# Column groups in turn at the end of a feed-forward, and its norm beside products, in an eight-core decoder step

**Trace summary.** The page is one execution under the profiler, slowest core; times in us unless marked ns, Lnnn a source line. Parts: engine busy times, 40 slices in busy tenths (PEclk is TensorE's granted clock), DMA queues, the critical chain, the costliest instruction groups (busy, mean ns, idle before and its releaser), DMA issues.

```text
span 988.9 us, 13925 instructions; the slowest of 8 cores (984.7 to 988.9 us)
## 1 busy us (share of the span) xinstructions
PE 885.6 (90%) x5592; PEld 824.9 (83%) x5592; DVE 588.1 (59%) x908; ACT 287.6 (29%) x434; POOL 388.5 (39%) x222
## 2 busy tenths in 40 slices
PE   5589999999999999999997976999999859888892
PEld 1179999999999999999997955999765859777891
DVE  2488958485857668595224659620044368777672
ACT  3152212122122121221212135421063235555531
POOL 0175545363543544444424117531030223545540
PEclk9789999999999999999999997899999779999897
DMA  8947627374746554252522111670057344666602
GB/s 265 326 153 234 213 83 229 107 232 120 224 131 203 145 167 160 96 192 86 108 85 85 44 43 42 152 192 23 1 174 136 108 170 140 224 214 206 197 2 21
DMA packets 57885, 141.74 MB, mean 143 GB/s; under 512 B 23029, under 2 KB 26885, under 8 KB 56070
## 3 DMA queue, kind: packets, MB, share of 16 engines
q1 hardware_dynamic: 57820, 140.84, 47.3%
HBM read 139.40 MB, written 8.69 MB: 150 GB/s over the span
## 4 chain that ended last, share of the span: by engine, by line
PE 67%; DVE 17%; ACT 6%; issue 5%; DMA 3%; SPq 1%; ACTq 0%; POOL 0%; DVEq 0%
PE psum L464 16%; PE psum L466 16%; PE psum L465 16%; ACT Whi L448 4%; PE psum L470 4%; DMA ADA<-in_w_ada_first 3%; DVE HF L555 2%; DVE GF L1378 2%; DVE JUNK L516 2%; PE psum L854 2%; DVE JUNK L519 2%; PE psum L687 2%; PE psum L471 2%; DVE Y L528 1%; PE psum L1471 1%
## 5 line engine op out<-in xcount | busy, mean ns | idle before, releaser
L455 POOL TENSOR_TENSOR Wlo<-RAW,Whi 128x1024 fp32r<-128x1024 f32 (+1 forms) x93 | 243.3, 2634 | 263.0 <-ACT Whi L448 263.0
L464 PE MATMUL psum<-H,Whi 128*128 128x352 f32 x784 | 254.8, 325 | 10.2 <-POOL H L581 6.1
L465 PE MATMUL psum<-H,Whi 128*128 128x352 f32 x784 | 254.0, 324 | 0.0
L466 PE MATMUL psum<-H,Wlo 128*128 128x352 f32 x784 | 253.9, 324 | 0.0
L448 ACT ACTIVATE Whi<-RAW 128x1024 fp32r<-128x1024 f32 x110 | 111.1, 1046 | 189.2 <-PE psum L466 118.3
L464 PEld LDWEIGHTS psum<-H,Whi 128*128 128x128 f32 x784 | 148.9, 190 | 11.6 <-issue 6.2
L470 PE MATMUL psum<-H,Whi 128*128 128x260 f32 x480 | 124.7, 356 | 29.4 <-DVE GU L1372 13.8
L465 PEld LDWEIGHTS psum<-H,Whi 128*128 128x128 f32 x784 | 148.9, 190 | 0.0
L466 PEld LDWEIGHTS psum<-H,Wlo 128*128 128x128 f32 x784 | 148.8, 190 | 0.0
L470 PEld LDWEIGHTS psum<-H,Whi 128*128 128x128 f32 x480 | 96.8, 202 | 33.3 <-DVE GU L1372 16.0
L660 DVE SCALAR_TENSOR_TENSOR Y<-psum,G,Y 128x352 f32<-128x352 f32 x176 | 101.5, 581 | 34.8 <-PE psum L466 34.8
(11 more groups left out here) (200 smaller groups left out, 1198.3 us busy)
## 6 DMA issues: line engine op xcount, KB each, us to landing
ADAT<-in_w_ada_t SPq DMA_DIRECT2D x56, 512.0 KB, 5.5
RAW<-in_ffn_wg SPq DMA_DIRECT2D x29, 512.0 KB, 5.2
RAW<-in_ffn_wu SPq DMA_DIRECT2D x29, 512.0 KB, 6.9
RAW<-in_ffn_wd SPq DMA_DIRECT2D x25, 512.0 KB, 6.1
ADA<-in_w_ada_first SPq DMA_DIRECT2D x8, 1024.0 KB, 21.9
RAWG<-in_ffn_wg SPq DMA_DIRECT2D x9, 512.0 KB, 5.0
RAWH<-in_ffn_wu SPq DMA_DIRECT2D x9, 512.0 KB, 4.7
rows_a<-lines_a SPq DMA_DIRECT2D x32, 138.8 KB, 6.0
```

The costliest lines, as they stand in the source:

```text
L455: eng.tensor_tensor(Wlo[q % RINGS][:, 0:n], RAW[raw_slot(q)][:, 0:n], Whi[q % RINGS][:, 0:n].bitcast(F32), ALU.subtract).then_inc(split_by ...
L464: pe.matmul(out, whi, xhi, start=first, stop=False)
L465: pe.matmul(out, whi, xlo, start=False, stop=False)
L466: return pe.matmul(out, wlo, xhi, start=False, stop=last)
```

**Starting point.**

| what | us |
|---|---|
| median of 3 runs | 994.39 (992.73 to 995.79) |
| profiled execution, span of the slowest core | 988.9 |
| TensorE busy in it | 885.6 (90%) |
| VectorE busy | 588.1 (59%) |
| ScalarE busy | 287.6 (29%) |
| GpSimd busy | 388.5 (39%) |
| spans of the 8 cores | 984.7 to 988.9 |
| mean granted TensorE clock of the cores | 0.950 to 0.956 |

**Task.**

```python
def swiglu(h, wg, wu, wd):
    return (jax.nn.silu(h @ wg) * (h @ wu)) @ wd
...
        mod = (jax.nn.silu(c) @ w_ada[l] + b_ada[l]).reshape(c.shape[0], 9, 1, D_MODEL)
        h = x * (1 + mod[:, 1]) + mod[:, 0]
        x = layer_norm(ALPHA * x + 0.5 * mod[:, 2] * swiglu(h, ffn1_wg[l], ffn1_wu[l], ffn1_wd[l]),
                       ln_g[l, 0], ln_b[l, 0])
        h = x * (1 + mod[:, 4]) + mod[:, 3]
        out, k_a, v_a, k_b, v_b = mixer(l, h)
...
def mixer_prompt(h, w_in, w_out, sinks, rel_bias):
    qa, ka, va, qb, kb, vb = split_proj(h, w_in)
```

**Change tried.** The last two chunks of the first feed-forward are worked by column group: up steps of the last chunk and both down steps for group 0, then the same for group 1. The mean of group 0 is summed between the gate and up products of group 1's first up step, its variance ahead of group 1's down steps; the mean of group 1 follows the first query tile and its variance the sixth. Both last down chunks' weights must be held at once, so the last two pieces get two further slots in the place of buffers that are free by then. Keys are projected for all five tiles of group 0 and then for group 1. The steps that make the attention's input are fused: scale and reciprocal root in one VectorE operation, the shift on ScalarE, in place in Y. Three query weight pieces have their low part made by VectorE, the key and bias tiles change places with each other in memory, and the bias loads for B are issued once the down steps are done, after six query pieces instead of before the last four down pieces.

```diff
+LAST_DOWN = PIECE_AT["ffn1_wd", FT - 2]
+def ring_slot(q):
+    return RINGS + q - LAST_DOWN if 0 <= q - LAST_DOWN < 2 else q % RINGS
+def ring_before(q):
+    return max((p for p in range(q) if ring_slot(p) == ring_slot(q)), default=None)
...
+        Whi += [arena.at(f"WhiL{i}", [P, D], F32R, at["ADAT"] + 8192 * i) for i in range(2)]
+        Wlo += [arena.at(f"WloL{i}", [P, D], F32R, at["ADAT"] + 8192 * i + 4096) for i in range(2)]
+        assert at["CB"] == at["ADAT"] + 12288
...
+            if q in (LAST_DOWN, LAST_DOWN + 1):
+                act.wait_ge(ada_used, NADA)
...
+        def rstd_dve(dve, g):
+            dve.wait_ge(ln_std, g + 1)
+            dve.reciprocal(RSTD[g][:, :], RSTD[g][:, :]).then_inc(ln_rstd, 1)
+            dve.wait_ge(ln_rstd, g + 1)
+        def query_input_dve(dve):
+            own = slice(P, P + 1)
+            dve.wait_ge(yq_raw, 1)
+            prep_step(dve, dve.tensor_tensor(xS[:, :, :], YQ[:, :, own], RSTD[0][:, own].unsqueeze(1).to_broadcast([P, KT, 1]), ALU.mult))
+            prep_step(dve, dve.tensor_tensor(xS[:, :, :], xS[:, :, :], A9[1][:, :, 1:2], ALU.mult))
+            prep_step(dve, dve.tensor_tensor(xS[:, :, :], xS[:, :, :], B9[1][:, :, 1:2], ALU.add))
+            dve.tensor_tensor(Y[:, :, own], xS[:, :, :], B9[1][:, :, 0:1], ALU.subtract)
+        def scale_tile_dve(dve, g, k):
+            for a, b in [(0, P), (P + 1, TG)] if g == 0 else [(0, TG)]:
+                cols = slice(g * TG + a, g * TG + b)
+                last = dve.scalar_tensor_tensor(Y[:, k, cols], Y[:, k, cols], A9[1][:, k, 0:1], RSTD[g][:, a:b], ALU.mult, ALU.mult)
+            last.then_inc(h_scaled, 1)
+        def tile_act(act, g, k):
+            act.wait_ge(h_scaled, KT * g + k + 1)
+            act.activation(Y[:, k, group(g)], Y[:, k, group(g)], ACT.Identity, bias=B9[1][:, k, 0:1]).then_inc(h_full_act, 1)
+            act.wait_ge(h_full_act, KT * g + k + 1)
+            act.activation(H[:, k, 0, group(g)], Y[:, k, group(g)], ACT.Copy).then_inc(h_hi, 1)
+        def tile_lo(pool, g, k):
+            pool.wait_ge(h_hi, h_at(1, g, k))
+            pool.tensor_tensor(H[:, k, 1, group(g)], Y[:, k, group(g)], H[:, k, 0, group(g)].bitcast(F32),
+                               ALU.subtract).then_inc(h_lo, 1)
...
         def unit(c, j, g):
-            return 4 * c + 2 * j + g
-        def up_pe(pe, c, j):
+            return 4 * c + (2 * j + g if c < CH - 1 else 2 * g + j)
...
+        def down_at(c, g):
+            return 2 * c + g if c < CH - 2 else 2 * (CH - 2) + 2 * g + c - (CH - 2)
+        def down_bank(v):
+            return bank[4 + (v % 4 if v < 2 * KT * (CH - 1) else v % 3)]
+        def up_pe(pe, c, j, groups=(0, 1), between=None):
             f = 2 * c + j
-            for g in range(2):
+            for g in groups:
...
-        def down_pe(pe, c, norm=False):
-            for g in range(2):
+        def down_pe(pe, c, groups=(0, 1)):
+            for g in groups:
                 pe.wait_ge(g_lo, unit(c, 1, g) + 1)
                 for d in range(KT):
-                    v = 2 * KT * c + KT * g + d
-                    out = bank[4 + v % 4][:, 0:TG]
-                    need(pe, y_evac, v - 3)
+                    v = KT * down_at(c, g) + d
+                    out = down_bank(v)[:, 0:TG]
+                    need(pe, y_evac, v - 3 if v < 2 * KT * (CH - 1) else v - 2)
...
-                    if norm and g == 1 and d == 2:
-                        mean_pe(pe, 0)
...
-        def down_dve(dve, c, g, norm=False):
-            for d in range(KT):
-                v = 2 * KT * c + KT * g + d
+        def down_dve(dve, c, g, tiles=range(KT)):
+            for d in tiles:
+                v = KT * down_at(c, g) + d
                 dve.wait_ge(down_done, v + 1)
-                b = bank[4 + v % 4]
+                b = down_bank(v)
...
-                if norm and d == 3:
-                    center_dve(dve, 0)
...
+        BOTH = (0, 1)
         FFN1_STEPS = []
-        for c in range(-1, CH):
-            if c + 1 < CH:
-                FFN1_STEPS += [("up", c + 1, j) for j in range(2)]
+        for c in range(-1, CH - 2):
+            FFN1_STEPS += [("up", c + 1, j, BOTH) for j in range(2)]
             if c >= 0:
-                FFN1_STEPS.append(("down", c, 0))
+                FFN1_STEPS.append(("down", c, 0, BOTH))
+        FFN1_LAST = len(FFN1_STEPS)
+        FFN1_STEPS += [("up", CH - 1, j, (0,)) for j in range(2)]
...
+            for q in range(last_ffn1 - 4, last_ffn1 + 6):
+                fetch(sp, q)
             sp.wait_ge(lines_spread, 16 * 64)
-            sp.wait_ge(ada_used, NADA)
+            sp.wait_ge(down_done, 2 * KT * CH)
             for s in range(4):
...
-            for q in range(last_ffn1 - 4, last_ffn1 + 13):
+            for q in range(last_ffn1 + 6, last_ffn1 + 13):
                 fetch(sp, q)
             sp.wait_ge(h_lo, h_at(1, 1, KT - 1))
-            sp.wait_ge(ln_var, 2)
             sp.dma_start(KM[:, :], bass.AP(io["const_mask"].tensor, 0, [[0, P], [1, T]])).then_inc(km_in, 16)
             sp.wait_ge(h_scaled, 2 * KT)
...
-            input_lo(pool, 1, 0)
+                if i <= FFN1_LAST:
+                    split_lo(pool, q)
+                    split_lo(pool, q + 1)
+                    q += 2
+            for j in range(2):
+                g_lo_pool(pool, unit(CH - 1, j, 1))
             for i in range(2):
                 split_lo(pool, q)
                 q += 1
-            input_lo(pool, 1, 1)
-            for i in range(12):
+            for k in range(KT):
+                tile_lo(pool, 0, k)
+            for i in range(6):
+                split_lo(pool, q)
+                q += 1
+            for k in range(KT):
+                tile_lo(pool, 1, k)
+                if k < 4:
+                    split_lo(pool, q)
+                    q += 1
+            while q < PIECE_AT["w_va", 3] + 1:
                 split_lo(pool, q)
                 q += 1
...
-                if kind == "down" and c == CH - 1:
-                    load_sqrt(act)
-                    square_act(act, 0)
-                split_hi(act, q)
-                split_hi(act, q + 1)
-                q += 2
-            std_act(act, 0)
-            square_act(act, 1)
-            input_hi(act, 1, 0)
-            std_act(act, 1)
+                if i <= FFN1_LAST:
+                    split_hi(act, q)
+                    split_hi(act, q + 1)
+                    q += 2
+            square_act(act, 0)
+            act.activation(YQ[:, :, :], Y[:, :, 0:NQ], ACT.Copy).then_inc(yq_raw, 1)
+            for j in range(2):
+                silu_act(act, unit(CH - 1, j, 1))
+                g_hi_act(act, unit(CH - 1, j, 1))
+            load_sqrt(act)
             for i in range(2):
                 split_hi(act, q)
                 q += 1
-            input_hi(act, 1, 1)
+            std_act(act, 0)
+            for k in range(KT):
+                tile_act(act, 0, k)
             for i in range(6):
                 split_hi(act, q)
                 q += 1
-            for t in range(5):
-                for g in range(2):
-                    act.wait_ge(k_done, 2 * t + g + 1)
-                    if t == 0 and g == 0:
-                        act.wait_ge(yq_set, 1)
-                    act.activation(KTILE[:, t, group(g)], bank[(2 * t + g) % 4][:, 0:TG], ACT.Copy).then_inc(k_evac, 1)
+            square_act(act, 1)
+            for i in range(2):
                 split_hi(act, q)
                 q += 1
+            std_act(act, 1)
+            for k in range(KT):
+                tile_act(act, 1, k)
+                if k in (3, 5):
+                    split_hi(act, q)
+                    q += 1
             split_hi(act, q)
             q += 1
+            split_hi(act, q)
+            q += 1
+            for g in range(2):
+                for t in range(5):
+                    act.wait_ge(k_done, 5 * g + t + 1)
+                    act.activation(KTILE[:, t, group(g)], bank[(5 * g + t) % 4][:, 0:TG], ACT.Copy).then_inc(k_evac, 1)
+                    if g and t < 4:
+                        split_hi(act, q)
+                        q += 1
...
-                    down_dve(dve, c, 0)
-                    if c == CH - 1:
-                        sample_dve(dve)
-                    down_dve(dve, c, 1, c == CH - 1)
-            center_dve(dve, 1)
-            input_dve(dve, 1, 0)
-            input_dve(dve, 1, 1)
+                    for g in groups:
+                        down_dve(dve, c, g)
+            for c in range(CH - 2, CH):
+                down_dve(dve, c, 0)
+            sample_dve(dve)
+            center_dve(dve, 0)
+            for j in range(2):
+                gf_dve(dve, unit(CH - 1, j, 1))
+            down_dve(dve, CH - 2, 1, range(2))
+            rstd_dve(dve, 0)
+            query_input_dve(dve)
+            for d in range(2, KT):
+                down_dve(dve, CH - 2, 1, (d,))
+                scale_tile_dve(dve, 0, d - 2)
```

(133 more changed lines are left out.)

41 lines of the change are left out of this document (20 added, 21 removed).

**Forecast.** TensorE was taken to set the pace until the first feed-forward ends, then a serial chain through the first norm. 994.4 - 21.7 us won + 5 us given back = 977.7, forecast as 978 us, range 971 to 986.

**Outcome.** New time over old: 1.0102, so slower.

The changed kernel takes 1003.25 us (median of 4 runs, 1000.77 to 1006.48) against 993.56 us before on the same chip: a ratio of 1.0102, 95% interval 1.007 to 1.0134. It is slower by about 1%, where 978 us was forecast.

What follows compares the result with a forecast made beforehand.

Steps and rivals of the forecast that it cites:

- The rival, that the order of columns itself made the kernel slower: Follow-ups' theory 2, with no chance given: the column order costs through VectorE and GpSimd interference, sums between products, keys by group.
- TensorE's 86 us between the last up step and the fifth query tile hold about 30 us unfed, and the new order can recover most of it.: Last up step to fifth query tile: 86.1 us, 56.4 us TensorE's work, about 29.7 us unfed or slow-clocked; 21.7 to win.
- VectorE's preparation of the modulation vectors stays and costs 8 us.: Before the first down tile: preparation remains, about 6 us stall plus 2 us at lower clock, 8 off the 29.7 us.
- 5 us for slow scalings and for the bias loads that may make weights late.: Second group's down steps and seventh query tile: slow VectorE work and bias loads for B together give back 5 us.
- Nothing behind the keys changes.: After the key products: unstated assumption; the forecast's sum has no term for later stages.
- The strongest way to the other side: weights 10 us late behind the bias loads, and a lower clock in each gap, 997 us.: Norm through queries: also all scalings and reciprocals slowed by GpSimd; over 22 us given back, 997 us; slower had 0.03.

**Why the prediction was wrong.**

The prediction forecast 978 us, 971 to 986; the kernel took 1003.25 us. The main cause of the outcome is the order of issue behind the faster part, in three places. First, 32 bias loads stand ahead of the seventh query tile's weights in the one load queue: with them moved behind the query and key weights and nothing else, the kernel went from 1.0102 to 0.9962 of the time before, 14 us. Second, the first value weight piece is fetched behind eight bias loads, and its split on ScalarE blocks the eviction of the key tiles: fetched first, with the other two places repaired, it gave some 8 us (0.989 to 0.981 of the kernel before, by the longest of cores 0 to 3; no interval). Third, two fewer weight splits before the end of attention hold back a fetch and, behind it, the stores that VectorE waits for: two more splits alone gave 6.5 us, and two fewer in the kernel before cost that kernel 7.6 us. Together some 28 us were lost. With all three repaired the change as a whole is worth 1.9%, some 18 us (969.6 beside 988.0 us), and 18 won less 28 lost is the 10 us by which the changed kernel was slower. The rival, that the order of columns itself made the kernel slower, is ruled out: the order stays in every repair, and with the places repaired the kernel is faster than before. How the 18 us divide between that order and the fused input steps that came with it was not measured.

Step by step:

- *TensorE's 86 us between the last up step and the fifth query tile hold about 30 us unfed, and the new order can recover most of it.* Right in mechanism: the first query tile was copied 36 us earlier. The size shows only once the queues let it through: the kernel with all three repairs runs at 0.981, where 978 of 994.4 us, the forecast, is 0.9835. That the two lie so close is in part luck, as the next term was some 6 us too large.
- *VectorE's preparation of the modulation vectors stays and costs 8 us.* It stayed, far smaller: 6 us of stall and 2 us of lower clock were counted, and TensorE waited 1.9 us there (6.2 in the kernel before) with the granted clock at 1.00. The last gated product and the preparation took 8.8 us in the kernel before (533.90 to 542.74 us) and 4.6 us after (520.24 to 524.81). Before, two of its small operations took 2.3 us each, beside two weight splits of GpSimd of 4.7 us together; after, GpSimd had only 0.94 us of work there. The Trainium skill, "SBUF — State Buffer", section "Who interferes with whom", says that a VectorE instruction with two inputs in SBUF contends with a GpSimd instruction that reads SBUF, and that the shared ports are an exclusive lock. The trace agrees: each slowed operation lasted about as long as one split.
- *5 us for slow scalings and for the bias loads that may make weights late.* This is the step that failed. The scalings and the reciprocal used up the 5 us alone: the second group's down steps took 20.0 us in core 3 (561.8 to 581.8 us), where 96 products at 0.156 us are 15.0. The bias loads cost 14 us on top. The prediction named their place and counted a small delay; the sum to make was the queue's own. 32 loads at about 0.5 us to issue are 16.4 us from the end of the down steps at 582.1 us, and the seventh tile's weights, issued at 599.1 us, could be split only at 605.3 us; TensorE had finished the sixth tile at 598.9 us. TensorE then stood for 12.6 us and ScalarE waited 22 us, and the second norm's square stood behind the late split in ScalarE's program, the eviction of the fourth query tile behind it in VectorE's.
- *Nothing behind the keys changes.* Unsaid in the prediction, and wrong: it followed the path through norm, queries and keys and did not count the weight splits of ScalarE through to the stores. That is 6.5 us, a term put at nothing. Nor did it follow the value piece, whose place in the queue had not changed at all: before, ScalarE waited 5.7 us for it and TensorE for no key eviction; with the keys earlier and their evictions behind its split, it cost some 8 us.
- *The strongest way to the other side: weights 10 us late behind the bias loads, and a lower clock in each gap, 997 us.* In part this is what happened: the weights behind the bias loads kept ScalarE waiting 22 us and TensorE 12.6 us, and the granted clock was 0.65 and 0.74 in the two gaps. The value piece and the late stores, 14.5 us together, were not in it. A chance of 0.03 was far too low for a way that had been named with its mechanism.

The trace of the kernel before already has the queue's sum. The same 32 bias loads took 15.6 us to issue there (core 3), ahead of the last four down pieces:

```profile
472.87 15.57 SPq L1047 DMA_DIRECT2D BIASB<-rows_b  x32
```

The Trainium skill, "DMA: Bandwidth & Descriptors", section "Anatomy of one DMA — SWDGE (gpsimd) path", says that DMA engines do not wait on semaphores, as any such wait happens on the issuing sequencer before dispatch. By that rule a load or store behind a fetch that waits for a buffer is not issued before that wait ends. The trace agrees for SyncE's queue, with stores issued at 795 to 797 us right behind a fetch at 792.7 us that waited for a split.

**What to carry to other kernels.**

When a stage is pulled forward, walk through every queue behind it in program order, the load queue and the splitting engine's too, and give each item its issue time and its need: an item that had slack because the stage was late is the next bottleneck. Count the items issued before each hand-over point on both sides of a diff; two splits moved past a loop held up stores that no one connects with them. If a diff moves a block of small loads, take the number of loads times the issue time from the profile before calling it small.

**What the runs showed of the hardware that was not expected.**

A load of 32 KB takes SyncE as long to issue as one of 512 KB, about 0.45 us, so the 32 small bias loads (32 to 96 KB) held the queue for 16.4 us, while the core's 16 DMA engines had a share of 0.58 and moved 81 GB/s. In the kernel before the same loads took 15.6 us. The small VectorE operations of 16 elements, 0.17 to 0.19 us each, took up to 2.34 us beside GpSimd's splits; with that work of GpSimd out of the way the chain of them took 4.6 us in place of 8.8.
